# Two more places for expert weights, each filled once, in a decoder layer with 32 experts

### Which function is being tuned?

```python
for l in range(DEPTH):
    u = rms_norm(h, norm_mix[l])
    h = h + hybrid_mixer(u, ...)
    u = rms_norm(h, norm_cross[l])
    m = rms_norm(mem, norm_mem[l])
    h = h + memory_cross_attention(u, m, w_cq[l], w_ckv[l], w_co[l])
    u = rms_norm(h, norm_moe[l]).reshape(B * S, D)
    h = h + moe_ffn(u, router_w[l], router_b[l], w_exp_gate[l], b_exp_gate[l],
                    w_exp_up[l], b_exp_up[l], w_exp_down[l], b_exp_down[l])
return rms_norm(h, norm_final)

def moe_ffn(...):       # for each expert e, on the tokens that chose it
    gate = jnp.minimum(xblk @ w_eg[e] + b_eg[e], SWIGLU_LIMIT)
    lin = jnp.clip(xblk @ w_eu[e] + b_eu[e], -SWIGLU_LIMIT, SWIGLU_LIMIT)
    hdn = gate * jax.nn.sigmoid(SWIGLU_ALPHA * gate) * (lin + 1.0)
    return hdn @ w_ed[e] + b_ed[e]      # then weighted and summed by token
```

### Which lines change?

Two places are added, numbered 8 (FIRST) and 9 (NINTH), each used once. FIRST is the whole of `gates` and takes part 0 once the cross-attention's probabilities are used (`s_cv`). NINTH takes part 7 and is put together from three pieces (two rows in `qk`, one in `v`, one in `const`); it is requested in the place in which part 5 was before, behind the last projection. The other parts move: 1 to 6 take the places that 0 to 5 had, 8 and 9 those of 6 and 7, and part 10 follows part 1 into its place. Parts 10 to 15 wait for the part nine before them, and from 16 on each waits for the part eight before it. As `gates` now holds weights until the first half product, the zeroing of `y_sb` and the load of the down biases into it wait for that (`s_half`), `spread` and `pick` move to `conv_z`, `spreadT` behind `xg`, the squares to `kmT` and `vm`, and the final gain to the end of `gates`, loaded on the queue of GpSimd.

```diff
         gc_sb = sb("gc_sb", [P, 2, T])
         gc_at = nc.sbuf_base - 2 * T * 4
         conv_z = sb("conv_z", [P, 2, T + CONV_K - 1])
+        conv_at = nc.sbuf_base - 2 * (T + CONV_K - 1) * 4
         mixT = flat_qk[:, TT * D:TT * D + DC * T].rearrange("p (c t) -> p c t", c=DC)
         memT = ring[:, 5 * SLOT_N + 2048:6 * SLOT_N].rearrange("p (c t) -> p c t", c=DC)
...
         hdn = region(512)
         hdnT = region(512).rearrange("p (j s) -> p j s", j=4)
         y_sb = region(512)
-        spread = region(2 * P).rearrange("p (a s) -> p a s", a=TT)
-        spreadT = region(2 * P).rearrange("p (a t) -> p a t", a=TT)
+        g_fin = region(D)
+        spread = nc.alloc_sbuf_tensor_at("spread", [P, TT, 2 * SLOTS], F32, offset=conv_at)
+        spreadT = nc.alloc_sbuf_tensor_at("spreadT", [P, TT, P], F32, offset=prob_at + 2 * DC * 2 * SLOTS * 4)[:, :, :]
         xg = nc.alloc_sbuf_tensor_at("xg", [P, 2, DC, 2 * SLOTS], F32, offset=prob_at)
         nh_hi = nc.alloc_sbuf_tensor_at("nh_hi", [P, TT, D], F32R, offset=v_at)
         nh_lo = nc.alloc_sbuf_tensor_at("nh_lo", [P, TT, D], F32R, offset=kmT_at)
-        pick = nc.alloc_sbuf_tensor_at("pick", [P, TT, 2, SLOTS], F32R, offset=gates_at + f * 4)
+        pick = nc.alloc_sbuf_tensor_at("pick", [P, TT, 2, SLOTS], F32R, offset=conv_at + TT * 2 * SLOTS * 4)
         bias_raw = ya[:, :, :].rearrange("p a n -> p (a n)").rearrange("p (u n) -> p u n", u=2)
         bias_top = nc.alloc_sbuf_tensor_at("bias_top", [P, 2, 512], F32R, offset=probT_at)
         bias = nc.alloc_sbuf_tensor_at("bias", [P, 2, 512], F32R, offset=ya_at)
...
         more_slots = (flat_qk[:, TT * D:TT * D + SLOT_N],
                       nc.alloc_sbuf_tensor_at("slot7", [P, SLOT_N], F32, offset=xT_at)[:, :])
         outp = normed
-        g_fin = flat_v[:, 2 * MH * T:2 * MH * T + D]
+        square_out = (kmT[:, :, :].rearrange("p m t -> p (m t)"), vm[:, :, :].rearrange("p a n -> p (a n)"))
+        FIRST, NINTH = 8, 9
+        ninth_rows = (flat_qk[:, 0:D], flat_qk[:, D:2 * D], flat_v[:, 2 * MH * T:2 * MH * T + D], const[:, C_DIST:C_DIST + D])
         ps = ctx.enter_context(nc.psum_tensor("ps", [P, 8 * 512], F32))
...
         s_yahi, s_yalo, s_ychi, s_yclo, s_mixhi, s_mixlo, s_memhi, s_memlo, s_x2hi, s_x2lo = (sem(n) for n in (
             "ya_hi_ready", "ya_lo_ready", "yc_hi_ready", "yc_lo_ready", "mix_hi_ready", "mix_lo_ready",
             "mem_hi_ready", "mem_lo_ready", "x2_hi_ready", "x2_lo_ready"))
-        s_slot = [sem(f"expert_part_loaded{n}") for n in range(8)]
+        s_slot = [sem(f"expert_part_loaded{n}") for n in range(10)]
         s_bias, s_bias_top, s_bias_split, s_bias_of = (sem(n) for n in (
             "bias_loaded", "bias_top_ready", "bias_split", "bias_selector_ready"))
         s_nhi, s_nlo = sem("normed_hi_ready"), sem("normed_lo_ready")
...
         SLOT_ORDER = (6, 5, 0, 1, 3, 4, 2, 7)
-        def part_place(w, k, fours=0):
+        def part_place(w, k, fours=0, peeled=False):
+
             n = 6 * w + k
-            return SLOT_ORDER[n % len(SLOT_ORDER)], 3 * fours + n // len(SLOT_ORDER) + 1
+            if peeled and n in (0, 7):
+                return (FIRST, 1) if n == 0 else (NINTH, 3)
+            if peeled and n < 7:
+                return SLOT_ORDER[n - 1], 1
+            return SLOT_ORDER[(n + 6) % 8], 3 * fours + (n - 10) // 8 + 2
+
+        def used_up(n):
+
+
+            e, k = n // 6, n % 6
+            return (s_gate, s_up, s_y)[k // 2] if k % 2 else s_half, e + 1 if k % 2 else 3 * e + k // 2 + 1
         w_in_q = io["w_in"].rearrange("(c p) (q n) -> q p c n", p=P, n=256)
         w_gate_q = io["w_gate"].rearrange("(c p) (q n) -> q p c n", p=P, n=256)
...
         def rows(s):
-            return (slot(s) if s < 6 else more_slots[s - 6]).rearrange("p (c n) -> p c n", c=4)
+            whole = slot(s) if s < 6 else flat_g if s == FIRST else more_slots[s - 6]
+            return whole.rearrange("p (c n) -> p c n", c=4)
+
+        def row(s, j):
+
+            return ninth_rows[j] if s == NINTH else rows(s)[:, j, :]
         block = ctx.enter_context(nc.Block())
-        def load_expert(sp, w, e, free):
+        def part_source(e, k):
             wg = io["w_exp_gate"][bass.ds(e, 1)].rearrange("e (p c) n -> p (e c) n", c=DC)
             wu = io["w_exp_up"][bass.ds(e, 1)].rearrange("e (p c) n -> p (e c) n", c=DC)
             wd = io["w_exp_down"][bass.ds(e, 1)].rearrange("e (b p j) n -> p b (e j) n", b=2, j=4)
-            parts = [wg[:, 0:4, :], wg[:, 4:8, :], wu[:, 0:4, :], wu[:, 4:8, :], wd[:, 0, :, :], wd[:, 1, :, :]]
+            return (wg[:, 0:4, :], wg[:, 4:8, :], wu[:, 0:4, :], wu[:, 4:8, :], wd[:, 0, :, :], wd[:, 1, :, :])[k]
+
+        def load_part(sp, n, peeled, free):
+
+            w, k = n // 6, n % 6
+            place_, _ = part_place(w, k, 0, peeled)
+            sp.wait_ge(*free)
+            if place_ == NINTH:
+                for at, count in ((0, 2), (2, 1), (3, 1)):
+                    dst = flat_qk[:, 0:2 * D].rearrange("p (c n) -> p c n", c=2) if count == 2 else \
+                        ninth_rows[at].rearrange("p (c n) -> p c n", c=1)
+                    sp.dma_start(dst, part_source(w, k)[:, at:at + count, :]).then_inc(s_slot[place_], 16)
+            else:
+                sp.dma_start(rows(place_), part_source(w, k)).then_inc(s_slot[place_], 16)
+
+        def load_expert(sp, w, e, free):
+
             for k in range(6):
                 place_, _ = part_place(w, k)
                 sp.wait_ge(*free[k])
-                sp.dma_start(rows(place_), parts[k]).then_inc(s_slot[place_], 16)
+                sp.dma_start(rows(place_), part_source(e, k)).then_inc(s_slot[place_], 16)
         def eight_before(e):
...
             sp.dma_start(rows(2), io["w_co"].rearrange("(c p) n -> p c n", p=P)).then_inc(s_co, 16)
             load_tail(UNITS_B + 6, UNITS_D)
-            first = ((s_unit, 2 + U_CKV), (s_unit, 2 + U_CQ), (s_lo, 2 * U_CQ), (s_lo, 2 * UNITS_D),
-                     (s_unit, 2 + UNITS_D), (s_unit, 2 + UNITS_D), (s_hp, 2 * TT), (s_lg, 1))
-            load_expert(sp, 0, 0, first[0:6])
-            load_expert(sp, 1, 1, first[6:8] + eight_before(1)[2:])
-            for w in range(2, 4):
-                load_expert(sp, w, w, eight_before(w))
+            for n, free in ((1, (s_unit, 2 + U_CKV)), (2, (s_unit, 2 + U_CQ)), (3, (s_lo, 2 * U_CQ)),
+                            (4, (s_lo, 2 * UNITS_D)), (5, (s_unit, 2 + UNITS_D)), (6, (s_unit, 2 + UNITS_D)),
+                            (7, (s_unit, 2 + UNITS_D)), (0, (s_cv, TT)), (8, (s_hp, 2 * TT)), (9, (s_lg, 1))):
+                load_part(sp, n, True, free)
+            for n in range(10, 16):
+                load_part(sp, n, True, used_up(n - 9))
+            for n in range(16, 24):
+                load_part(sp, n, True, used_up(n - 8))
             with sp.Fori(1, E // 4) as i:
                 for w in range(4):
                     load_expert(sp, w, 4 * i + w, eight_before(4 * i + w))
...
             nc.gpsimd.tensor_scalar(counting[:, 2, :], ident, ELSEWHERE, None, ALU.mult).then_inc(s_counting, 1)
             pool.wait_ge(s_hp, 2 * TT)
+            nc.gpsimd.memset(spread[:, :, :], 0.0).then_inc(s_zero, 1)
+            pool.wait_ge(s_half, 1)
             nc.gpsimd.memset(y_sb, 0.0).then_inc(s_zero, 1)
-            nc.gpsimd.memset(spread[:, :, :], 0.0).then_inc(s_zero, 1)
             pool.wait_ge(s_zero, 7)
             for half in range(2):
                 pool.dma_start(y_sb[half * SLOTS:half * SLOTS + E, :],
                                io["b_exp_down"][:, half * 512:(half + 1) * 512]).then_inc(s_bd, 16)
+            pool.dma_start(g_fin, io["norm_final"].rearrange("(a d) -> a d", a=1).to_broadcast([P, D])).then_inc(s_gfin, 16)
         @block.tensor
...
                                                     stop=(tt == TT - 1 and part is nh_lo), skip_group_check=True)
                 last.then_inc(s_gat, 1)
-            def wide(b, k0, w, fours, w0, row, wait_second=None):
-
-
-                if row is not None:
-                    nc.tensor.matmul(bank(b), bias_of[:, w % 2, :], bias[:, row, :],
+            def wide(b, k0, w, fours, w0, bias_row, wait_second=None, peeled=False):
+
+
+                if bias_row is not None:
+                    nc.tensor.matmul(bank(b), bias_of[:, w % 2, :], bias[:, bias_row, :],
                                      start=True, stop=False, skip_group_check=True)
                 for part in range(2):
                     if part and wait_second:
                         wait_second()
-                    s, landed = part_place(w, k0 + part, fours)
+                    s, landed = part_place(w, k0 + part, fours, peeled)
                     pe.wait_ge(s_slot[s], 16 * landed)
                     for j in range(4):
                         for half in range(2):
                             last = nc.tensor.matmul(bank(b)[half * SLOTS:(half + 1) * SLOTS, :],
```

(23 more changed lines are left out.)

### What does the profiler show before the change?

One profiled execution on the slowest core, in us unless ns is written; L12 is line 12 of the kernel. 1 busy time (PEld: TensorE's weight loads), 2 busy tenths in 40 slices (PEclk: granted clock), 3 DMA queues, 4 the chain that ended last, 5 costly groups with the idle time before them and its releaser, 6 DMA issues.

```text
span 1342.1 us, 17465 instructions
## 1 busy us (share of the span) xinstructions
PE 1257.5 (94%) x7258; PEld 701.4 (52%) x7258; DVE 372.5 (28%) x587; ACT 291.5 (22%) x426; POOL 19.1 (1%) x33
## 2 busy tenths in 40 slices
PE   6999999999999999999999989999998999999896
PEld 5999999999964333333333333333333333333332
DVE  4445555677544111211111111111111111111111
ACT  4444554554441101011010110101011010101101
POOL 0000000020000000000000000000000000000000
PEclk9999999999999999999999999999999999999998
DMA  9654344285558999999999999999999999999994
GB/s 327 208 187 140 115 154 144 106 267 174 219 233 350 422 428 428 428 427 427 429 428 429 428 429 427 428 429 429 428 429 427 428 429 429 429 428 429 427 429 175
DMA packets 86390, 467.34 MB, mean 348 GB/s; under 512 B 5612, under 2 KB 59060, under 8 KB 61780
## 3 DMA queue, kind: packets, MB, share of 16 engines
q1 hardware_dynamic: 85892, 465.66, 85.1%
q0 software_dynamic: 320, 0.66, 0.2%
q10 hardware_dynamic: 144, 0.52, 0.1%
HBM read 465.78 MB, written 1.05 MB: 348 GB/s over the span
## 4 chain that ended last, share of the span: by engine, by line
PE 56%; DMA 36%; DVE 4%; issue 2%; ACT 1%; SPq 0%; DVEq 0%; ACTq 0%
PE ps L759 25%; PE ps L510 22%; DMA ring<-in_w_exp_up 16%; DMA ring<-in_w_exp_gate 15%; DMA slot<-in_w_exp_up 3%; DMA slot<-in_w_exp_gate 3%; PE ps L728 2%; PE ps L545 1%; PE ps L662 1%; PE ps L803 1%; DVE gates L1414 1%; DVE xg L1401 1%; PE ps L596 1%; ACT gates L1052 1%; PE ps L526 1%
## 5 line engine op out<-in xcount | busy, mean ns | idle before, releaser
L759 PE MATMUL ps<-ring,xg 128*64 128x512 f32 x1536 | 347.8, 597 | 22.7 <-DMA ring<-in_w_exp_gate 17.6
L759 PEld LDWEIGHTS ps<-ring,xg 128*64 128x64 f32 x1536 | 103.3, 136 | 236.0 <-issue 182.8
L510 PE MATMUL ps<-xT_hi,cut 128*128 128x256 f32 x1024 | 186.5, 282 | 4.0 <-DVE xT_lo L1119 4.0
L759 PE MATMUL ps<-ring,gates 128*64 128x512 f32 x768 | 171.5, 595 | 11.0 <-ACT gates L1052 11.0
L510 PEld LDWEIGHTS ps<-xT_hi,cut 128*128 128x128 f32 x1024 | 158.7, 189 | 4.4 <-ACT cut L889 4.4
L1127 DVE TENSOR_TENSOR cut<-ring,cut 128x1024 fp32r<-128x1024 f32 x108 | 128.1, 1228 | 72.9 <-ACT cut L889 72.7
L1319 DVE TENSOR_SCALAR bias_of<-const 128x128 fp32r<-128x128 f32 x33 | 9.4, 286 | 474.9 <-PE ps L759 474.9
L510 PE MATMUL ps<-xT_lo,cut 128*128 128x256 f32 x512 | 127.4, 281 | 0.0
L889 ACT CAST cut<-ring 128x1024 fp32r<-128x1024 f32 x108 | 107.9, 1049 | 81.9 <-PE ps L510 79.1
L759 PEld LDWEIGHTS ps<-ring,gates 128*64 128x64 f32 x768 | 53.2, 137 | 112.4 <-issue 95.7
L510 PEld LDWEIGHTS ps<-xT_lo,cut 128*128 128x128 f32 x512 | 96.9, 189 | 0.0
(11 more groups left out here) (222 smaller groups left out, 1181.4 us busy)
## 6 DMA issues: line engine op xcount, KB each, us to landing
ring<-in_w_exp_gate SPq DMA_DIRECT2D x48, 2048.0 KB, 33.0
ring<-in_w_exp_up SPq DMA_DIRECT2D x48, 2048.0 KB, 35.4
ring<-in_w_exp_down SPq DMA_DIRECT2D x48, 2048.0 KB, 34.5
ring<-in_w_in SPq DMA_DIRECT2D x30, 1024.0 KB, 5.4
qk<-in_w_exp_gate SPq DMA_DIRECT2D x8, 2048.0 KB, 31.5
slot<-in_w_exp_gate SPq DMA_DIRECT2D x8, 2048.0 KB, 34.0
qk<-in_w_exp_up SPq DMA_DIRECT2D x8, 2048.0 KB, 35.0
slot<-in_w_exp_up SPq DMA_DIRECT2D x8, 2048.0 KB, 35.4
```

What stands on the lines that cost most here:

```text
L510: last = nc.tensor.matmul(bank(b, j * T, T), s_, m_, start=(c == 0 and wp + xp == 0), stop=(c == DC - 1 and wp == 1))
L759: last = nc.tensor.matmul(bank(b)[half * SLOTS:(half + 1) * SLOTS, :], w0(part, j), rows(s)[:, j, half * 512:(half + 1) * 512], start=(row ...
```

### How fast was the old version?

| | before |
|---|---|
| median of 3 runs | 1345.14 us (1343.47 to 1348.52) |
| the profiled execution: its time, its span | 1343.96 us, 1342.1 us |
| granted clock of TensorE | 0.995 |
| TensorE busy (matmul) | 1257.5 us, 94% |
| VectorE, ScalarE busy | 372.5 us, 291.5 us |
| read from HBM | 465.78 MB, mean 348 GB/s |
| chain that ended last | PE 56%, DMA 36%, DVE 4% |

### What happened to the run time?

Change in run time: -0.25%.

The changed kernel takes 1344.50 us (median of 20 runs, 1340.05 to 1346.57), the kernel before 1347.72 us (median of 20, 1343.47 to 1350.16). The ratio is 0.9975, 95% interval 0.9966 to 0.9983: 3.4 us faster (2.3 to 4.6), where 2.0 were forecast. The profiled execution took 1344.91 us, span 1343.0 us.

What follows compares the result with a forecast made beforehand. Weight transfers bind from the expert stage on, so the end follows their last pause. Of 9.8 us filled, 466.9 - 464.9 = 2.0 us remain at part 18, the rest becoming waits for TensorE: 1343.2 us, range 1340.5 to 1346.0.

Steps and rivals of the forecast that it cites:

- That the transfers bound the stage: Expert stage to the end: weight transfers at 428 GB/s bind; an expert's six parts take 29.4 us, TensorE 27.4.
- Where the gain goes: Expert stage entry: of 9.8 us of added transfers 2.0 remain; parts 10, 16 and 18 wait for TensorE.
- The failed term: Part 18 starts at 466.9 us before and 464.9 after the change, so 2.0 us are gained.
- the pause that the forecast called the last: Before: the refill waiting for half of the first down product (435.7 us), with data flowing at 437.5.
- the forecast's way of counting: One extra place: part 12 waits again for half of the first down product, last pause unchanged, ratio 1.000.
- The way to slower: Down biases fetched after the first half product, about 423.4 us, needed at 428.6; landing only at 438 gives 1352 us.
- The final gain's 0.5 MB: Its load, about 1.2 us, moves into the new pauses and costs nothing.
- The absolute time: Whole kernel: 1343.2 us, range 1340.5 to 1346.0; within 0.5% 0.87, faster 0.08, slower 0.05.

### Why was the prediction right in direction, in mechanism but for one pause, and its sum too small?

**What set the outcome.** The two extra places fill 9.8 us of idle transfers with weights (two parts of 2 MB at 4.9 us), but the places are used once, and what comes after waits until TensorE has used the parts before. Only 3.4 us (2.3 to 4.6) of the 9.8 reach the end. Two runs show it directly. With half of the first four experts' products left out, so that places come free sooner, the two places brought 7.0 us (1336.14 against 1343.15 us with the old eight places and the same products left out; 6.0 in the two profiled executions, less the clock). With 16 needless products ahead of the first gate product the first up product started 3.56 us later, and the changed kernel lost its whole gain: 1348.02 us, 1.0006 of before, although ten parts were in hand. From the last late release on, the transfers run at 420 to 428 GB/s, and the time follows that release.

**That the transfers bound the stage** was right: 428 GB/s between 500 and 1300 us before and after, and an expert's parts take 29.4 us against TensorE's 27.4. (The two starts that the forecast names for the 27.4, 412.13 and 439.69, are 27.6 apart; from 421.54 to 448.92 it is 27.4. Nothing hangs on it.)

**Where the gain goes** was right in the main. The forecast said that part 10 would wait for the end of the first gate product and that the last pauses would be ahead of parts 16 and 18. The trace has part 10's request at 423.68 us, at the end of that product (414.58 + 9.06), and those of parts 16 and 18 at 457.04 and 467.74. The forecast had 452.4 and 463.1; of the 4.6 us between, 4.5 are the low clock in the profiled execution, which delays the first up product from 421.54 to 426.03 us. The pause ahead of part 18 is not one of all engines, though: at its deepest 10 of the 16 are still active, and 12 in a second execution.

**The failed term: when part 18 starts before, and what that start means.** The sum took the 16 DMA engines for one: part 18 at 466.9 us before, at 464.9 after, 2.0 us gained. For the engine that is first this holds. It ends its share of part 18 at 471.7 and 472.0 us in two executions before, and at 469.7 in both after: 2.1 us. (Here and below each execution's times are less what its TensorE is late, mostly for the low clock, by the start of the first up product: 2.44 us in the second execution before, 4.49 and 4.31 in the two after.) But a part has landed only when the last engine has ended its share, and before the last one stood 2.6 and 2.9 us behind the first at this point, after 0.8 and 1.7. Before, the pause that the forecast called the last, ahead of part 12, is one of the leading engines only: at its deepest 10 of the 16 are still active in one execution and 15 in the other, so the engine behind does not wait there and keeps its arrears. After the change, the pause ahead of part 16 is one of all sixteen in both executions (0 active), which lines them up again. The two pauses, first before, then changed, with the share of the DMA engines in the last column but one:

```profile
437.50:438.50 1.00, 1.00 (x8) 0.30 (x6) 0.00 (x0) 0.00 (x0) 0.00 (x0) 1.00 0.74 246
...
457.00:458.00 1.00, 1.00 (x6) 0.29 (x4) 0.00 (x0) 0.00 (x0) 0.00 (x0) 1.00 0.08 33
```

At the end of part 187 the spread is 3.2 and 3.8 us before, 2.1 and 2.0 after. Less TensorE's delay, the last end of part 187 moves from 1302.1 and 1302.9 us to 1298.8 and 1298.7, by 3.8 us: 2.3 of the first engine and 1.5 of spread. The whole spans, less the same delay, say the same (1342.1 and 1342.7 before, 1338.5 and 1338.4 after). Both agree with the timed 3.4 (2.3 to 4.6). The low stretch at 378 to 382 us, 1.2 us of the delay taken off, came in three of the five profiled executions with the new layout of the small buffers and in none of the three with the old; whether the change brings it is not shown, and if it does, it takes back a part of the gain.

**The last pause of all engines** is the one to count from, as far as the traces show. Before it is ahead of part 8 (asked for at 415.76 us), after the change ahead of part 16 (asked for at 457.04, less the delay 452.55). From 415.76 eight parts of 4.9 us later is 454.96, so this count gives 2.4 us; and with one extra place instead of two, where all sixteen last pause ahead of part 9 (423.54, less 4.35 is 419.19), it gives 415.76 + 4.9 - 419.19 = 1.5 us.

**One extra place instead of two** was 1.6 us faster than before (0.4 to 3.0), where the forecast's way of counting gave nothing. Its request of part 12 is before's (440.21 us, 435.86 + 4.35 of delay), its first engine gains only 0.2 us at part 18, and its last end of part 187 comes 1.6 us sooner, with a spread of 2.0 us as in the changed kernel. This is near the 1.5 us just counted. So the gain of the two places does not come from the pause ahead of part 12 alone. Of the 3.8 us of the two places the same count leaves 1.4 open.

**What makes the engines stand apart** is seen only by coincidence in time, not in a run that takes it away. There are two candidates. One is the slow first packets behind a pause (1.0 to 1.9 us instead of 0.61): in one execution before, the spread rose behind such a pause from 0.5 to 2.0 us from one part to the next. The other is the 16 KB instruction fetches, one for each expert up to about 630 us, each holding one engine for about 1.1 us and slowing its next packet from 0.61 to 1.1 us. At one of them the last engine of before falls from 1.60 to 2.57 us behind; at six later ones together it falls only to 3.2. The Trainium skill, in "Runtime: NRT & Kernel Launch", section "Instruction fetch mechanics", says that the instruction memory is refilled in 16 KiB blocks over a DMA queue of its own and calls the cost of crossing such a block mostly hidden; the block size agrees with the 16384-byte packets of this trace. How much of the 1 us that a fetch takes on one engine is hidden in a stage bound by transfers, no run here shows. The Trainium skill, in "DMA: Bandwidth & Descriptors", section "Why a DMA increments its semaphore by 16 and not by 1", says that the engines of one DMA finish independently and that only the full 16 means all data landed; the spreads of 0.4 to 3.8 us here agree. Before, a fetch (at 437.2 us) and two pauses of some engines (about 427.7 and 438.2 us) come behind the last pause of all engines; in the changed kernel their counterparts come ahead of it, and their arrears are wiped out. By an estimate from the packets, 1.1 us for the fetch and 0.5 for the slow packet, the fetch alone would fit the 1.4 us left open above, but it is not told apart from the pauses by any run. Whether the moved loads of the down biases and the final gain have a share in the gain also stays open: they are moved in the one-place kernel as in the changed one.

**The way to slower did not come.** It was that the down biases, now loaded after the first half product, land late. They were asked for at 421.10 us and landed 2.2 us after issue; their first reader starts at 432.98 us, right at the end of the up product. No weights are moved at that time, which may be why they land sooner than the 6.9 us of before. The final gain's 0.5 MB, asked for at 422.15 us, landed 4.2 us later at 426.4, mostly in the same idle stretch, which ends with the first weights of part 10 at 424.9; what it cost was not measured alone.

**The absolute time.** 1343.2 us was counted down from a median of three runs, 1345.14. Over 20 runs the kernel before has 1347.72. The range of 1340.5 to 1346.0 holds 1344.50, but by two errors that cancel in part, which is luck: a base 2.6 us low and a gain 1.4 us small. (1345.14 less 2.0 is 1343.1, not 1343.2.)

### What carries over to other kernels?

A buffer that is filled once ahead of a stream bound by transfers is worth only what it moves the last late release, not its bytes: write down which use frees the place of each following request, add the time of a transfer for each, and take the latest. To keep more of it, free the following places sooner: with the first four experts' products halved the same two places brought 7.0 us instead of 3.4. And look at the last of the DMA engines, not at their sum: a pause in which some of them still work does not reset the one that is behind, so count from the last pause in which all of them stand still.

### What was not expected of the hardware?

- The sixteen DMA engines drift apart and stay so: 0.4 us at part 9 and 3.2 to 3.8 us at part 187 in before, while the first and the last go on at the same pace (4.9 us a part). A pause of all of them brings them within 0.6 and 0.8 us again (part 17 in two executions of the changed kernel).
- TensorE's granted clock fell to its low level (1.2 GHz, a granted clock of 0.50) at 409 to 412 us in six of the eight profiled executions and not in the other two; between 400 and 410 us TensorE is idle for 1.2 to 1.8 us in all eight alike. Where the whole first gate product follows (four executions), it takes 8.7 to 9.3 us instead of 7.02 at 2.4 GHz. The Trainium skill, "TensorE: Matmul & The Clock Gate", Part 1, says of a kernel's start that the number of matmuls at the low clock differs from run to run of one kernel; here the same is seen in the middle of one. From the start of the gathering to that of the up product 15.4 us pass in each of these four executions, and 12.1 in before. As the needless products showed, such a delay goes into the time in full, so the low clock costs 3.3 us, nearly as much as the whole change brings.
